# One core: the expert ranking of a part moved into the HGRN stage of the next part

**Profiler page.** One profiled execution on the slowest core, in us unless ns is written; L12 is line 12 of the kernel. 1 busy time (PEld: TensorE's weight loads), 2 busy tenths in 40 slices (PEclk: granted clock), 3 DMA queues, 4 the chain that ended last, 5 costly groups with the idle time before them and its releaser, 6 DMA issues. The chain is left out here.

```text
span 5398.0 us, 52185 instructions
## 1 busy us (share of the span) xinstructions
PE 4379.6 (81%) x19476; PEld 2656.5 (49%) x19476; DVE 2560.4 (47%) x6173; ACT 644.0 (12%) x1462; POOL 2216.4 (41%) x2052
## 2 busy tenths in 40 slices
PE   8988976988889668999988669999998765666667
PEld 6865755765556335655556347655556440000000
DVE  2521038654433586745533586544443385444420
ACT  1111011111110001112210101122220010000000
POOL 0000000122235355456655333445554427777765
PEclk8988988778879778999999878899999885566679
DMA  4311441454469787878889776778779858999998
GB/s 145 109 35 34 136 157 59 153 178 143 136 223 358 262 303 284 301 282 305 300 305 370 256 237 241 290 244 283 276 260 344 315 175 325 377 409 396 409 373 347
DMA packets 367306, 1367.55 MB, mean 253 GB/s; under 512 B 40912, under 2 KB 45264, under 8 KB 359632
## 3 DMA queue, kind: packets, MB, share of 16 engines
q0 software_dynamic: 294912, 1073.87, 54.5%
q1 hardware_dynamic: 70992, 286.14, 14.8%
q10 hardware_dynamic: 1152, 4.19, 0.2%
HBM read 1359.85 MB, written 4.19 MB: 253 GB/s over the span
## 5 line engine op out<-in xcount | busy, mean ns | idle before, releaser
L415 PE MATMUL PS<-ARENA 128*128 128x256 f32 (+7 forms) x15184 | 3585.3, 478 | 903.7 <-DMA ARENA<-in_v,ARENA 488.5
L415 PEld LDWEIGHTS PS<-ARENA 128*128 128x128 f32 (+3 forms) x15184 | 2112.2, 182 | 2268.3 <-DMA ARENA<-in_v,ARENA 1087.6
L1471 POOL DMA_INDIRECT ARENA<-in_u,ARENA x1024 | 1132.1, 1106 | 2664.5 <-DVE ARENA L1008 1658.6
L1008 DVE CUSTOM_DVE_ANT_0 ARENA<-ARENA 128x1024 f32<-128x1024 f32 x1024 | 1231.0, 1220 | 409.7 <-DMA ARENA<-in_u,ARENA 404.5
L1481 POOL DMA_INDIRECT ARENA<-in_v,ARENA x1024 | 1084.0, 1059 | 499.4 <-issue 251.6
L759 ACT ACTIVATE ARENA<-PS 128x256 f32<-128x256 f32 (+5 forms) x672 | 273.1, 418 | 3217.8 <-PE PS L415 3137.5
L1288 DVE TENSOR_REDUCE ARENA<-PS 128x1 f32<-128x144 f32 (+7 forms) x128 | 99.2, 775 | 673.5 <-PE PS L415 673.5
L415 PE MATMUL PS<-ARENA,ckvn 128*128 128x128 f32 (+1 forms) x1536 | 210.9, 287 | 5.1 <-ACT ARENA L889 4.4
L415 PE MATMUL PS<-krT,ARENA 64*128 64x512 f32 (+3 forms) x448 | 206.6, 543 | 0.0
L415 PEld LDWEIGHTS PS<-ARENA,ckvn 128*128 128x128 f32 (+1 forms) x1536 | 176.6, 181 | 20.1 <-ACT ARENA L889 8.2
L415 PE MATMUL PS<-ckvn,ARENA 128*128 128x512 f32 (+2 forms) x512 | 183.2, 480 | 2.8 <-ACT ARENA L759 1.7
(11 more groups left out here) (147 smaller groups left out, 1930.7 us busy)
## 6 DMA issues: line engine op xcount, KB each, us to landing
ARENA<-in_whg SPq DMA_DIRECT2D x144, 512.0 KB, 4.3
ARENA<-in_wmix SPq DMA_DIRECT2D x96, 512.0 KB, 5.2
ARENA<-in_wmix SPq DMA_DIRECT2D x32, 1024.0 KB, 5.8
ARENA<-in_wpq SPq DMA_DIRECT2D x64, 512.0 KB, 4.3
ARENA<-in_wh SPq DMA_DIRECT2D x64, 448.0 KB, 4.3
ARENA<-in_wout SPq DMA_DIRECT2D x8, 2048.0 KB, 11.0
ARENA<-in_u,ARENA POOLq DMA_INDIRECT x1024, 6.2
ARENA<-in_v,ARENA POOLq DMA_INDIRECT x1024, 6.5
```

The costliest lines, as they stand in the source:

```text
L415: return pe.matmul(out, lhsT, rhs, start=start, stop=stop, skip_group_check=True)
L1008: dve.tensor_tensor_reduce(UR[slot], UR[slot], HB2[B // NB % 2][:, B % NB, :], 1.0, 0.0, ALU.mult, ALU.add, GA[B % 2][:, k:k + 1]).then_in ...
L1471: pool.indirect_dma_start(UR[n % NU], None, a["u"], bass.IndirectOffsetOnAxis(ap=EIDX2[part % 2][:, B % NB, k:k + 1], axis=0)).then_inc(go ...
```

**Old kernel.**

| | before |
|---|---|
| median of three runs | 5388.74 us (5386.71 to 5403.61) |
| profiled execution: its own time / its span | 5399.82 us / 5398.0 us |
| TensorE busy | 4379.6 us (81%) |
| VectorE busy | 2560.4 us (47%) |
| ScalarE busy | 644.0 us (12%) |
| GpSimd busy | 2216.4 us (41%) |
| first issue of the last ranking stage | 4308.55 us |

**Task.**

```python
def peer_ffn(h, w_query, sub_keys, u_table, v_table):
    q = (ht @ w_query).reshape(T, PEER_HEADS, 2, PEER_HALF)
    s = jnp.einsum('thpd,hpnd->thpn', q, sub_keys)
    s_top, i_top = lax.top_k(s, PEER_TOPK)
    cand = s_top[:, :, 0, :, None] + s_top[:, :, 1, None, :]
    best, sel = lax.top_k(cand.reshape(T, PEER_HEADS, PEER_TOPK * PEER_TOPK), PEER_TOPK)
    experts = ...
    gates = jax.nn.softmax(best, axis=-1)
    def apply(args):
        u = jnp.take(u_table, eb, axis=0)
        a = jnp.einsum('tkd,td->tk', u, xb)
        act = jax.nn.gelu(a) * gb
        vv = jnp.take(v_table, eb, axis=0)
        return jnp.einsum('tk,tkd->td', act, vv)
```

**Change tried.** The ranking is no stage of its own for parts 0 to 2. Ranking queries and scores of head h are computed inside head h of the next part's HGRN, with one PSUM bank for both in turn; VectorE ranks head h - 1 there, four operations after each recurrence step and the rest at the head's end, and the last head in the latent stage. Second copies of the ranking's buffers are gone, and it works in place. The last part's ranking stands behind the last barrier. The quotas are new. `xk` is loaded into the buffer that norm overwrites, and the next part's `xt` and first HGRN weights are requested in the norm stage; the latent weights come in seven pieces into buffers of HGRN. In attention, exp comes ahead of the job copies on ScalarE, and one copy ahead of the wait for exp on VectorE. The diff, cut (renumbered barriers and the ranking's unchanged arithmetic left out):

```diff
-STAGES = ("hgrn", "latent", "attend", "mix", "norm", "topk")
-QUOTA = {1: (50, 9, 80, 50, 12, 55), 2: (50, 9, 105, 48, 12, 32), 3: (46, 8, 128, 44, 10, 20)}
+STAGES = ("hgrn", "latent", "attend", "mix", "norm")
+QUOTA = {1: (44, 10, 140, 48, 14), 2: (44, 10, 142, 46, 14), 3: (44, 10, 146, 44, 12), 4: (48,)}
...
         return 0
-    n = STAGES.index(stage)
+    n = 0 if stage == "rank" else STAGES.index(stage)
...
-        GX, GZ, TH, W = (new(NSEL) for _ in range(4))
+        GX, W = (new(NSEL) for _ in range(2))
...
+        at(hgrn_end)
+        HT = new3(KD, TOK)
+        rank = top[0]
+        wpq = [new3(KD, P) for _ in range(2)]
+        wsk = new3(2, P)
+        qT = new3(2, TOK)
+        SS = new4(2, NB, P)
...
+        CA = new3(NB, TOP * TOP)
...
+        OH = new(NB * TOP * 2 * TOP)
...
+        WC = [wF, wG, wQ, wI, HT.rearrange("p a b -> p (a b)")[:, 0:KD * P].rearrange("p (x y) -> p x y", x=KD),
+              HT.rearrange("p a b -> p (a b)")[:, KD * P:2 * KD * P].rearrange("p (x y) -> p x y", x=KD), wpq[0]]
...
-        assert max(top[0], hgrn_end) <= ARENA_W - 7 * KD * P
-        at(ARENA_W - 7 * KD * P)
-        wc = new4(KD, 7, P)
...
-        CA, CA2 = new3(NB, TOP * TOP), new3(NB, TOP * TOP)
-        bv = new3(NB, TOP)
...
+            def ranking(H):
+
+                sp.wait_ge(sem["pq"], H)
+                for j in range(2):
+                    sp.dma_start(wpq[j], a["wpq"][H % PH, j]).then_inc(sem["wpq_in"], 16)
+
+            def sub_keys(H):
+
+                sp.wait_ge(sem["ps"], H)
+                sp.dma_start(wsk, a["wsk"][H % PH]).then_inc(sem["wsk_in"], 16)
...
                 if part == 0:
-                    first_head(0)
+                    sp.dma_start(XT, a["xt"][0]).then_inc(sem["xt_in"], 16)
+                    for n, (name, w) in enumerate((("F", wF), ("G", wG), ("Q", wQ), ("I", wI))):
+                        sp.dma_start(w, a["whg"][0, n]).then_inc(sem[f"w{name}_in"], 16)
+                else:
+                    ranking(H)
+                    sub_keys(H)
                 for h in range(1, HG):
+                    if part and h > 1:
+                        ranking(H + h - 1)
                     for n, (name, w) in enumerate((("F", wF), ("G", wG), ("Q", wQ), ("I", wI))):
                         sp.wait_ge(sem[name], h + HG * part)
                         sp.dma_start(w, a["whg"][h, n]).then_inc(sem[f"w{name}_in"], 16)
+                        if part and h > 1 and name == "F":
+                            sub_keys(H + h - 1)
                 if part == 0:
                     sp.dma_start(LN2, a["ln2"]).then_inc(sem["q_in"], 16)
                     sp.wait_ge(sem["m_dve"], 7)
-                sp.dma_start(wc, a["wc"]).then_inc(sem["wc_in"], 16)
-                end_stage(sp, 6 * part)
+                else:
+                    ranking(H + PH - 1)
+                    sub_keys(H + PH - 1)
+                    sp.wait_ge(sem["pq"], H + PH)
...
+                for j in range(4, 7):
+                    sp.dma_start(WC[j], a["wc"][j]).then_inc(sem["wc_in"], 16)
+                for j, name in enumerate("FGQI"):
+                    sp.wait_ge(sem[name], HG * part + HG)
+                    sp.dma_start(WC[j], a["wc"][j]).then_inc(sem["wc_in"], 16)
...
-                sp.dma_start(XK, a["xk"][part]).then_inc(sem["xk_in"], 16)
-                end_stage(sp, 6 * part + 4)
...
+                sp.dma_start(HB2[part % 2], a["xk"][part]).then_inc(sem["xk_in"], 16)
                 if part < PARTS - 1:
-                    first_head(part + 1)
...
-                end_stage(sp, 6 * part + 5)
+                    sp.dma_start(XT, a["xt"][part + 1]).then_inc(sem["xt_in"], 16)
+                    sp.wait_ge(sem["wo"], 2 * NB * (part + 1))
+                    for n, (name, w) in enumerate((("F", wF), ("G", wG), ("Q", wQ), ("I", wI))):
+                        sp.dma_start(w, a["whg"][0, n]).then_inc(sem[f"w{name}_in"], 16)
+                end_stage(sp, 5 * part + 4)
+            for H in range(PH * (PARTS - 1), PH * PARTS):
+                ranking(H)
+                sub_keys(H)
             sp.wait_ge(sem["out_done"], 16 * NBLK)
...
             pe.wait_ge(sem["m_dve"], 7)
 
+            def rank_queries(H):
+
+                pe.wait_ge(sem["wpq_in"], 32 * H + 32)
+                pe.wait_ge(sem["pse"], H)
+                for j in range(2):
+                    last = product(wide(2)[:, TOK * j:TOK * j + TOK], lambda kt: wpq[j][:, kt, :], lambda kt: HT[:, kt, :])
+                last.then_inc(sem["pq"], 1)
+
+            def rank_scores(H):
+
+                pe.wait_ge(sem["wsk_in"], 16 * H + 16)
+                pe.wait_ge(sem["pqe"], H + 1)
+                for j in range(2):
+                    for b in range(NB):
+                        c = P * (NB * j + b)
+                        last = mm(wide(2)[:, c:c + P], qT[:, j, cols(b)], wsk[:, j, :], True, True)
+                last.then_inc(sem["ps"], 1)
...
+            def v_indices(part):
+
+                pe.wait_ge(sem["eidx"], PH * (part + 1))
+                for b in range(NB):
+                    last = pe.transpose(bank(4)[:, cols(b)], EF[:, b, :], ident)
+                last.then_inc(sem["vt"], 1)
...
-                    b = {"F": 0, "G": 1, "Q": 2, "I": 3}[name]
+                    b = {"F": 0, "G": 1, "Q": 0, "I": 3}[name]
...
+                    if name == "Q":
+                        pe.wait_ge(sem["sig"], g + 1)
+                    if name == "F":
+                        pe.wait_ge(sem["qd16"], g)
...
                         mm(bank(6)[:, 32 * p:32 * p + 32], Spp[p % 2] if p else S_all[:, h, :],
                            qd32[:, 32 * p:32 * p + 32], False, True).then_inc(sem["inter"], 1)
                         until(goal(part, "hgrn", (h + (p + 1) / 10) / HG))
+                        if part and p == 1:
+                            rank_queries(PH * (part - 1) + h)
+                        if part and p == 5:
+                            rank_scores(PH * (part - 1) + h)
                     all_of(more)
                     if following:
                         all_of(project(g + 1, "Q"))
...
+                if part:
+                    v_indices(part - 1)
                 for what, arg, _, b, at_, _ in JOBS[part, 0]:
                     job(0, what, arg, b, at_)
+                pe.wait_ge(sem["vidx"], part)
...
+
+            for h in range(PH):
+                H = PH * (PARTS - 1) + h
+                rank_queries(H)
+                rank_scores(H)
+                for x in range(4):
+                    until(goal(PARTS, "rank", (h - 1 + (x + 1) / 4) / PH))
+            until(goal(PARTS, "rank", 1))
+            v_indices(PARTS - 1)
             until(QN)
...
+                    H = PH * (part - 1)
+                    if part and h >= 2:
+                        softmax(H + h - 2)
                     until(goal(part, "hgrn", (h + 0.3) / HG))
+                    if part:
+                        rank_queries(H + h)
...
+                    if part:
+                        rank_scores(H + h)
...
-                        takes(n, 0)
                         nk = keys_of(part, n % NB)
                         act.wait_ge(sem["ngm"], NB * MH * part + n + 1)
                         run(PR[n % 2][:, 0:nk], PS[:, 0:nk], ACT.Exp, "exp", scale=SCALE,
                             bias=smx[:, 2 + n % 2:3 + n % 2], accum_out=smx[:, 4 + n % 2:5 + n % 2])
+                        takes(n, 0)
...
+            big = -3e38
+
+            def rank(part):
+
...
+                    dve.wait_ge(sem[name], base + n * k)
+
+                for h in range(PH):
+                    H = PH * part + h
+                    mine = slice(h * TOP, h * TOP + TOP)
+                    if h:
+                        yield from gates(H - 1, slice(h * TOP - TOP, h * TOP))
+                    B1 = H * 10 * NB
+                    dve.wait_ge(sem["pse"], H + 1)
+                    yield from wave(lambda s: dve.max(tV(s)[:, 0:8], S(s)), 2 * NB, 1, "dv", B1)
+                    yield from wave(lambda s: dve.max_index(tI(s)[:, 0:8], tV(s)[:, 0:8], S(s)), 2 * NB, 2, "dv", B1)
+                    yield from wave(lambda s: dve.match_replace(S(s), tV(s)[:, 0:8], S(s), big), 2 * NB, 3, "dv", B1)
+                    yield from wave(lambda s: dve.max(tV(s)[:, 8:16], S(s)), 2 * NB, 4, "dv", B1)
+                    yield from wave(lambda s: dve.max_index(tI(s)[:, 8:16], tV(s)[:, 8:16], S(s)), 2 * NB, 5, "dv", B1)
+                    dve.tensor_copy(tif[:, :, 0, :], ti[:, 0, :, :]).then_inc(sem["t2nd"], 1)
+                    yield False
...
+                    yield False
...
+                    yield False
+                    dve.wait_ge(sem["dvc"], H * DVC + 7)
+                    dve.tensor_copy(EIDX[:, :, mine], EF[:, :, mine]).then_inc(sem["eidx"], 1)
+                    yield True
+                yield from gates(PH * part + PH - 1, slice(NSEL - TOP, NSEL))
+
+            def take_indices(part):
```

(148 more changed lines are left out.)

191 lines of the change are left out of this document (84 added, 107 removed).

**Estimate beforehand.** The prediction took TensorE and VectorE taking turns as the bound where the change acts, not bandwidth, and gathers in the tail. 571 + 130 + 15 - 222 - 220 - 20 = 254 us gained gave 5135 us, range 5050 to 5240.

**Effect.** New time over old: 0.9682, so faster.

The changed kernel takes 5214.73 us in the median (5204.76 to 5224.29, four runs), the kernel before 5387.73 us in its four runs. The ratio is 0.9682, with a 95% interval of 0.9641 to 0.9723: 173 us are gone. Spans of the two profiled executions: 5216.5 us and 5398.0 us, so the traces have 181.5 us to explain.

The account below looks back on a forecast made before the run.

Parts of the forecast that it names:

- Three ranking stages leave the path: Ranking of parts 1 to 3 as stages of its own: 141, 247 and 183 us, together 571 us, leave the path.
- HGRN gives back 60 us in each of three parts: HGRN of parts 2 to 4: 60 us more each; second part estimated at 300 to 315 us instead of 247.
- TensorE has about 250 us in the second part's HGRN: Second part's HGRN: TensorE's 226 us plus some 55 at a better clock, less six expert steps, give about 250 us.
- The way to a slower kernel: HGRN: ranking operations delay TensorE each recurrence step and one-bank hand-offs add waits; 12 us extra per head, 5420 us; slower 0.04.
- The moved expert steps cost attention 1.9 us each: Attention: 60, 37 and 18 more expert steps cost about 220 us; the last ranked head adds 14 us per latent stage.
- The new order in attention brings 15 us: Attention: running exp ahead of the copies shortens a few waits, 15 us back.
- The tail loses 94 gathers: Tail, bound by gathers at 1.39 us each: some 94 leave, 130 us, less 20 us for a denser, single-buffered last ranking.

**Why the prediction was right in sign and range, and where its steps were off.**

I forecast 5135 us and a gain of 254 us; the kernel took 5214.73 us and gained 173 us, a ratio of 0.9682 (0.9641 to 0.9723). **The cause of the gain is two nearly equal halves.** The new order in attention (exp ahead of the job copies on ScalarE, one copy ahead of the wait for exp on VectorE), put alone into the kernel before, gives a ratio of 0.9861 (71 us). The moved ranking with its quotas and earlier loads, with the old order in attention, gives 0.9863 (74 us). The two ratios multiply to 0.973, and together they measured 0.968, so the halves add up within the intervals. The half for the ranking was not split further: what the new quotas and the earlier loads of inputs and weights bring by themselves was not tried.

Step by step:

- *Three ranking stages leave the path, 571 us.* Right: 141, 247 and 183 us are gone.
- *HGRN gives back 60 us in each of three parts, because both engines then have some 250 us of work.* This is the step that failed. The stages went from 247, 245 and 267 us to 368, 385 and 386, 380 us more instead of 180. VectorE's work was sized right: it had 243 us in the second part, forecast 247. I took a stage with 250 us of work on each engine for a stage of 310 us, without asking in what order each engine meets its pieces. TensorE computed some eight microseconds of ranking queries in mid-recurrence while VectorE idled (7.96 us in one head); VectorE did the held-over ranking operations at the head's end while TensorE idled (11.42 us), 67 us over one stage. In all, TensorE's idle time in the three stages rose from 60 to 244 us. With 16 of those operations moved into the gap and nothing else, the three stages lost 107 us and the kernel took 5124.07 us; with the queries moved into TensorE's wait instead they lost 99 us and it took 5108.66 us. Either edit brings the kernel to within 30 us of the forecast, and about half of the 200 us is thereby shown to be the order.
- *TensorE has about 250 us in the second part's HGRN, 226 from before and some 55 for the ranked heads at a better clock.* This term was mis-sized, and it is the other half of that step. The two add up to 281 us (less the matmuls of six steps), and 281 us is what TensorE was busy, at a granted clock of 0.81. The 250 us hold only if the whole stage runs at about 0.92 (an estimate: 226 us at 0.78 and seven eighths of 78 us at 0.79 are 231 us at full clock), and the three stages had no more than 0.83, or 0.87 with the 16 operations in the gap. With the 16 operations in the gap the three stages still took 93 us more than forecast, and TensorE's busy time in them was 893 us, as against 895 in the changed kernel. Against the kernel before, only the third part's HGRN lost clock, from 0.93 to 0.83: with busy time 226 us before and 307 us after, some 22 to 33 of its added 140 us are the lower clock, and 59 us are added idle time. (The 22 to 33 are an estimate: busy time times clock is 255 us there, and 265 us for the same matmuls with the 16 operations in the gap; at 0.93 these would be 274 and 285 us.) In the second part the clock rose from 0.78 to 0.81, and in the fourth it stayed at 0.83.
- *The way to a slower kernel: ranking operations hold up TensorE at every recurrence step, 12 us a head.* In size it came near, as 200 us over 21 ranked heads are 9.5 us a head more than forecast. Its place was another: TensorE waited 1.5 us for the recurrence steps in the second part's HGRN, and 67 us at the heads' starts.
- *The moved expert steps cost attention 1.9 us each, 220 us, and the last ranked head costs 14 us in each latent stage.* Over-sized. With the new order in both kernels, latent and attention of parts two to four went from 354, 450 and 591 us to 408, 552 and 595, 160 us for three heads and 119 steps (115 of them in attention), where I had 262. In the third part they are dear, 102 us for 38 steps and a head, and TensorE waits 39.8 us for `v` rows there, where it waited 4.1 us with the new order alone. In the fourth, 20 steps and a head cost 4 us.
- *The new order in attention brings 15 us.* Right in mechanism, and mis-sized: it brought 71 us. On VectorE a copy that TensorE needed waited behind exp, and on ScalarE exp waited behind another copy; with either link undone alone the kernel took 0.9887 and 0.9878 of its time before, with both 0.9861. I counted only the waits.
- *The tail loses 94 gathers, 130 us, less 20.* It lost 64 us. Entering 20 steps further on is 40 gathers less, and 40 times 1.39 us is 56. The other 28 steps only went into the last ranking, which became longer for them (161 us before, 199 after): those 199 us hold 72 gathers, and the first 212 us from the same place held 70 before. So the 56 gathers of these steps, 78 us less 20 in my sum, brought 8 us. Work moved from one stretch into its neighbour was counted as saved.

The errors went both ways. HGRN came out 200 us dearer and the tail 46 us, attention 180 us cheaper; the range held because they nearly cancelled, and that is luck. With attention as dear as forecast, the kernel would have taken about 5395 us, no less than before.

The Trainium skill (Perfetto Trace Analysis, section Per-engine timelines) says that VectorE, ScalarE and GpSimd are strict FIFO. The traces agree, with 11.42 us of TensorE's idle time in which a copy of 0.42 us, whose input was complete, stood behind 7 us of ranking and a dot product. The Trainium skill (TensorE: Matmul & The Clock Gate, Part 1: The HAM clock gate) says that the default state is throttled and activity releases the throttle. The first part's attention agrees: 0.81 with TensorE idle 45 us, 0.88 with 33 us. The moved queries do not follow so simply, as TensorE idled less there (42 us instead of 87 in the second part's HGRN) and the clock stayed at 0.81; why is open.

**What to carry to other kernels.**

Before work is interleaved into another stage, write down for each engine where its pieces stand in its order, not only their sums: a piece on one engine belongs where the other has its long piece. Work moved from one stretch into its neighbour is not saved: 28 expert steps moved from the tail into the last ranking brought 8 us, as the ranking became 38 us longer. When a sum takes a better clock for granted, write down the clock that it needs: 250 us needed 0.92, and the stage had 0.81. When one wait feeds another, look for the cheapest link to undo, since undoing a second may bring nothing more.

**What the runs showed of the hardware.**

I had not expected the granted clock to carry most of a small change in waits. In the first part's latent and attention, a stretch of the same 1070 matmuls, TensorE's busy time was 252.27, 250.56, 230.97, 229.46, 227.99 and 225.24 us at clocks of 0.81, 0.82, 0.88, 0.89, 0.90 and 0.91, in six kernels that idled 45, 45, 33, 33, 37 and 36 us there. The product of busy time and clock is 203 to 205 us in all six. Between the first two and the other four, 8 to 12 us less of idle time came with 20 to 27 us less of busy time.

The product is no fixed measure of the work everywhere. In the second part's HGRN, with 1344 matmuls each time, it is 227 us in the changed kernel, and 239 us both with the 16 operations moved into the gap and with the queries moved to the head's start. Nor does a high busy time go with a high clock there: in the kernel before, TensorE was busy 42.4 of 44 us from 1029 to 1073 us, at a granted clock of 0.68.
